# Three gated-unit products among the last scan heads, and the group norms of y·silu(z) rooted per token as columns

### What is the reference?

```python
def _mixer(n, w_in, ...):
    glu_in, z, xbc, dt_raw, gate_in = jnp.split(n @ w_in, cuts, axis=-1)
    u_a, u_b = jnp.split(glu_in, 2, axis=-1)
    u = u_a * jax.nn.sigmoid(u_b)                      # gated unit, 1024 wide
    u = jax.nn.silu(_layernorm(_causal_dwconv(u, cv_dw_w, cv_dw_b), cv_ln_g, cv_ln_b))  # 31 taps
    y_cv = u @ w_cv_out
    ...
    y = _ssd(xh, dt, a, bm, cm)                        # 32 heads of 64
    y = y + d_skip.astype(f32)[:, None] * xh
    y = y.reshape(bsz, seq, D_INNER).astype(n.dtype) * jax.nn.silu(z)     # D_INNER = 2048
    gs = D_INNER // SSM_GROUPS                         # 4 groups of 512
    y = _rmsnorm(y.reshape(bsz, seq, SSM_GROUPS, gs), ssm_norm_g.reshape(SSM_GROUPS, gs))
    y_ssm = y.reshape(bsz, seq, D_INNER) @ w_ssm_out
    g_cv, g_ssm = jnp.split(jax.nn.sigmoid(gate_in), 2, axis=-1)
    return (g_cv * y_cv + g_ssm * y_ssm) @ w_mix_out
```

### What was edited?

Two things are changed together.

1. The first three gated-unit products (chunk 0 both halves, chunk 1 first half) are issued after pairs 12, 13 and 14 of the scan, into banks 0 to 2. The other 13 follow after the last pair as before. Each product now waits for its own slab; before, the two slabs of a block of four chunks were waited for together.
2. In the group norm of y·silu(z) TensorE sums the squares into four columns (tokens on the partitions, 128x4), ScalarE takes the root of 128x4, VectorE the reciprocal of 128x4, and TensorE spreads the four columns over 512 tokens and all partitions with four 128x128 products with the identity (`group_spread`). VectorE scales straight from that PSUM bank. The reciprocal comes at steps 6, 10, 14 and 18 of `z_step` and the scaling at steps 9, 13, 17 and 21; before, both came at steps 7, 11, 15 and 19. The sums and spreads have a bank for each group (3, 4, 5, 7), and the waits of the gate and SSM products on RSTD become waits on the scalings that read these banks.

```diff
--- before.py
+++ after.py
@@ -173,6 +173,8 @@
         RMEAN, VSUM = TAIL[:, 3072:3584], TAIL[:, 3584:4096]
         ZQ, ZACC = v3(TAIL[:, 8192:9728], T), v3(TAIL[:, 9728:10752], T)
         SPARE = sb("SPARE", 4)
+        ZROOT = sb("ZROOT", NT)[:, :]
+        Z_BANK = (3, 4, 5, 7)
         CVT, VBT = (ap.rearrange("p (q k t) -> p q k t", q=4, k=4) for ap in (S0[:, 4096:8192], S1[:, 0:4096]))
         MIX57 = (v3(TAIL[:, 9216:9728], 256), v3(TAIL[:, 10240:10752], 256), v3(S1[:, 0:512], 256))
         MIXU = (v3(TAIL[:, 9728:10240], 256), v3(TAIL[:, 8192:9728], 768)[:, :, 0:256], v3(S1[:, 512:1024], 256))
@@ -421,7 +423,7 @@
             for t in range(NT):
                 m = pe.transpose(PS[:, 3, 72 * t:72 * t + 72], LGT[0:72, P * t:P * t + P], ident[0:72, 0:72])
             m.then_inc(S("router_product"), 1)
-            pe.wait_ge(S("rstd_root"), 7)
+            pe.wait_ge(S("rstd_root"), 3)
             for t in range(NT):
                 m = mm(PS[:, 7, t:t + 1], RSTD[0:1, P * t:P * t + P], ones[0:1, 0:1], True, True)
             m.then_inc(S("router_product"), 1)
@@ -514,7 +516,7 @@
             pe_second(pe, mm, stats)
 
         def act_moe(act, squares_done, root):
-            act.wait_ge(S("rstd_used"), 7)
+            act.wait_ge(S("rstd_used"), 3)
             act.dma_start(POSI, a["positions_2"].to_broadcast([P, T])).then_inc(S("pos_landed"), 16)
             for j in range(4):
                 act.dma_start(PCOL[32 * j:32 * j + 32, :], a["inv_freq"].rearrange("(f o) -> f o", o=1)) \
@@ -694,7 +696,7 @@
 
 
         SLAB2 = NSLAB1 + 3 * (NEXP // 2)
-        SQB, RTB = 24, 8
+        SQB, RTB = 24, 4
         SQL, RTL, PJL, MGL, MPL, EARLY = 15, 8, 31, 32, 28, 4
         W_KC, W_KW, W_NZ = 4 * 512 + 512, 4 * 512 + 512 + 512, 3352
         SBQ, SBK = v3(S0[:, 0:2048], T), v3(S0[:, 2048:4096], T)
@@ -2082,7 +2084,7 @@
                 acc, c = ZACC[:, g % 2, :], 4 * g
                 pool.wait_ge(S("zsq_ready"), c + 2)
                 if g >= 2:
-                    pool.wait_ge(S("zsum"), g - 1)
+                    pool.wait_ge(S("zsum"), 2 * (g - 2) + 1)
                 pool.tensor_tensor(acc, ZQ[:, c % 3, :], ZQ[:, (c + 1) % 3, :], ALU.add).then_inc(S("zsq_used"), 2)
                 for k in (c + 2, c + 3):
                     pool.wait_ge(S("zsq_ready"), k + 1)
@@ -2113,7 +2115,7 @@
 
             mix_matrix_sums(0)
             pool.wait_ge(S("vsq_ready"), 2)
-            pool.wait_ge(S("zsum"), 4)
+            pool.wait_ge(S("zsum"), 7)
             pool.tensor_tensor(ZACC[:, 0, :], ZQ[:, 0, :], ZQ[:, 1, :], ALU.add).then_inc(S("vsq_used"), 2)
             for k in range(2, KD):
                 pool.wait_ge(S("vsq_ready"), k + 1)
@@ -2292,29 +2294,46 @@
             pe.wait_ge(S("scalar_milestone"), AFTER["cums_copied"] + 2)
             group_cb(0)
             group_cb(1)
+            def glu_bank(n, half):
+
+                return (0, 1, 2)[2 * n + half] if 2 * n + half < EARLY_GLU else 2 * (n % 4) + half
+
+            def glu_product(n, half):
+                landed(pe, GL0 + 2 * (n // 4) + half)
+                w = v3(slot(GL0 + 2 * (n // 4) + half), 512)
+                for k in range(KD):
+                    m = mm(PS[:, glu_bank(n, half), :], w[:, k, P * (n % 4):P * (n % 4) + P], nT[:, k, :], k == 0, k == KD - 1)
+                m.then_inc(S("chunk_product"), 1)
+
+            EARLY_GLU = 3
             for c in range(KI):
                 pair_y(c)
                 if c % 4 == 3 and c < 8:
                     group_cb(c // 4 + 2)
+                if KI - 4 <= c < KI - 4 + EARLY_GLU:
+                    glu_product((c - KI + 4) // 2, (c - KI + 4) % 2)
 
             pe.wait_ge(S("m_ready"), HEADS)
             pe.wait_ge(S("y_out"), KI)
-            for cb in range(2):
-                landed(pe, GL0 + 2 * cb)
-                landed(pe, GL0 + 2 * cb + 1)
-                for j in range(4):
-                    n = 4 * cb + j
-                    if n >= 4:
-                        pe.wait_ge(S("u_ready"), n - 3)
-                    for half in range(2):
-                        w = v3(slot(GL0 + 2 * cb + half), 512)
-                        for k in range(KD):
-                            m = mm(PS[:, 2 * (n % 4) + half, :], w[:, k, P * j:P * j + P], nT[:, k, :], k == 0, k == KD - 1)
-                        m.then_inc(S("chunk_product"), 1)
+            for n in range(KD):
+                if n >= 4:
+                    pe.wait_ge(S("u_ready"), n - 3)
+                for half in range(2):
+                    if 2 * n + half >= EARLY_GLU:
+                        glu_product(n, half)
 
             def group_sum(g):
                 pe.wait_ge(S("zsq_used"), 4 * g + 4)
-                mm(PS[:, 3 + g % 2, :], ones[:, :], ZACC[:, g % 2, :], True, True).then_inc(S("zsum"), 1)
+                for t in range(NT):
+                    m = mm(PS[:, Z_BANK[g], t:t + 1], ZACC[:, g % 2, P * t:P * t + P], ones[:, 0:1], True, True)
+                m.then_inc(S("zsum"), 1)
+
+            def group_spread(g):
+
+                pe.wait_ge(S("zroot"), 2 * g + 2)
+                for t in range(NT):
+                    m = mm(PS[:, Z_BANK[g], P * t:P * t + P], ZROOT[:, t:t + 1].to_broadcast([P, P]), ident[:, :], True, True)
+                m.then_inc(S("zsum"), 1)
 
             pe.wait_ge(S("u_ready"), 7)
             for c in range(KI):
@@ -2326,9 +2345,9 @@
                     m = mm(PS[:, c % 3, :], w[:, k, P * (c % 4):P * (c % 4) + P], nT[:, k, :], k == 0, k == KD - 1)
                 m.then_inc(S("chunk_product"), 1)
                 if c % 4 == 2 and c > 4:
-                    if c // 4 >= 3:
-                        pe.wait_ge(S("rstd_root"), 1 + c // 4 - 2)
                     group_sum(c // 4 - 1)
+                if c % 4 == 0 and c > 4:
+                    group_spread(c // 4 - 2)
 
             pe.wait_ge(S("z_silu"), KI)
 
@@ -2340,23 +2359,28 @@
                     for j in range(4):
                         if cb:
                             pe.wait_ge(S("gate_sig"), j + 1)
+                        elif j == 1:
+                            group_spread(2)
                         elif j == 2:
-                            pe.wait_ge(S("rstd_root"), 1 + 2)
+                            pe.wait_ge(S("u_ready"), KD)
                             group_sum(3)
                         elif j == 3:
-                            pe.wait_ge(S("rstd_root"), 1 + 3)
+                            pe.wait_ge(S("norm_scaled"), AFTER["yn_ready"] + 4)
                         for k in range(KD):
                             m = mm(PS[:, j, :], w[:, k, P * j:P * j + P], nT[:, k, :], k == 0, k == KD - 1)
                         m.then_inc(S("gate_product"), 1)
+                    if cb == 0:
+                        group_spread(3)
                     for kh in range(2):
                         landed(pe, SSM_AT[cb, kh])
                         w = v3(slot(SSM_AT[cb, kh]), 512)
-                        pe.wait_ge(S("rstd_root"), 1 + 4)
                         pe.wait_ge(S("norm_scaled"), AFTER["yn_ready"] + 8 * kh + 8)
                         pe.wait_ge(S("u_ready"), KD)
                         for j in range(4):
                             if cb and kh == 0:
                                 pe.wait_ge(S("mix_ready"), j + 1)
+                            elif kh == 0 and j in (1, 3):
+                                pe.wait_ge(S("norm_scaled"), AFTER["yn_ready"] + (12 if j == 1 else 16))
                             for k in range(KD):
                                 m = mm(PS[:, 4 + j, :], w[:, k, P * j:P * j + P], XS[:, 8 * kh + k, :],
                                        kh == 0 and k == 0, kh == 1 and k == KD - 1)
@@ -2438,6 +2462,10 @@
                 sq[0] += 1
 
             roots = [0]
+
+            def group_root(g):
+                act.wait_ge(S("zsum"), 2 * g + 1)
+                act.activation(ZROOT, PS[:, Z_BANK[g], 0:NT], ACT.Sqrt, bias=EPSC[:, 0:1], scale=1.0 / 512).then_inc(S("zroot"), 1)
 
             def root(bank, n, count, sums="square_used", bias=EPSC[:, 0:1]):
 
@@ -2526,8 +2554,8 @@
                         act.wait_ge(S("zsq_used"), c - 3)
                     act.activation(ZQ[:, (c - 1) % 3, :], XS[:, c - 1, :], ACT.Square).then_inc(S("zsq_ready"), 1)
                     if c >= 6 and c % 4 == 2:
-                        root(3 + (c // 4 - 1) % 2, 512, c // 4, "zsum")
-            root(4, 512, 4, "zsum")
+                        group_root(c // 4 - 1)
+            group_root(3)
             for n in range(KD):
                 act.wait_ge(S("gate_product"), n + 1)
                 if n >= 4:
@@ -2763,13 +2791,18 @@
                 if c < KI:
                     dve.wait_ge(S("z_silu"), c + 1)
                     dve.tensor_tensor(XS[:, c, :], XS[:, c, :], ZS[:, c % 2, :], ALU.mult).then_inc(S("yz_ready"), 1)
-                if c >= 7 and c % 4 == 3:
-                    g = (c - 7) // 4
-                    rstd()
```

(14 more changed lines are left out.)

### Where does the old version spend its time?

One profiled execution on the slowest core, in us unless ns is written; L12 is line 12 of the kernel. 1 busy time (PEld: TensorE's weight loads), 2 busy tenths in 40 slices (PEclk: granted clock), 3 DMA queues, 4 the chain that ended last, 5 costly groups with the idle time before them and its releaser, 6 DMA issues.

```text
span 3137.9 us, 41713 instructions
## 1 busy us (share of the span) xinstructions
PE 2619.7 (83%) x14981; PEld 1558.5 (50%) x14982; DVE 1249.3 (40%) x2243; ACT 753.2 (24%) x1366; POOL 657.4 (21%) x675
## 2 busy tenths in 40 slices
PE   7996999999957666666666666999899999998998
PEld 3444444447842222222222222667558877755687
DVE  3558599415550000000000004752474538235544
ACT  3127012102121111111111111224553113165420
POOL 1005002103430000000000003221065451203642
PEclk9998999999979888888888887999999999988999
DMA  8346222233347999999999996231002223200030
GB/s 235 116 160 222 81 81 75 86 134 107 139 166 315 424 424 425 425 425 425 424 425 424 424 425 234 77 126 55 1 1 81 81 82 122 81 27 1 19 116 27
DMA packets 126996, 605.48 MB, mean 193 GB/s; under 512 B 16436, under 2 KB 27284, under 8 KB 101284
## 3 DMA queue, kind: packets, MB, share of 16 engines
q1 hardware_dynamic: 111776, 581.58, 46.5%
q0 software_dynamic: 12192, 17.53, 2.2%
q10 hardware_dynamic: 2916, 4.85, 0.4%
HBM read 588.73 MB, written 15.11 MB: 192 GB/s over the span
## 4 chain that ended last, share of the span: by engine, by line
PE 61%; DMA 24%; DVE 10%; ACT 2%; issue 2%; SPq 1%; POOL 0%; DVEq 0%; ACTq 0%; POOLq 0%
PE PS L2130 32%; DMA S<-in_w 22%; PE PS L1915 21%; PE PS L985 6%; DVE S L2794 3%; PE PS L1235 1%; DVE TAIL L727 1%; DVE TAIL L1656 1%; DMA ring<-in_w_ada 0%; SPq L350 0%; DMA TAIL<-decay_rows 0%; DVE RSTD L1612 0%; DVE TAIL L2722 0%; DVE S L1699 0%; DVE PS L1795 0%
## 5 line engine op out<-in xcount | busy, mean ns | idle before, releaser
L2130 PE MATMUL PS<-nT,ring 128*128 128x512 f32 x1248 | 552.2, 601 | 16.3 <-ACT TAIL L2522 8.5
L2130 PE MATMUL PS<-S 128*32 128x256 f32 (+3 forms) x3328 | 356.6, 547 | 154.6 <-DMA S<-in_w 133.3
L2130 PE MATMUL PS<-ring,S 128*32 128x256 f32 (+3 forms) x3400 | 341.4, 542 | 161.9 <-DMA ring<-in_w 121.2
L2130 PEld LDWEIGHTS PS<-nT,ring 128*128 128x128 f32 x1248 | 237.7, 193 | 310.3 <-issue 291.3
L2130 PEld LDWEIGHTS PS<-ring,S 128*32 128x32 f32 (+1 forms) x3400 | 142.7, 129 | 334.0 <-issue 302.1
L669 DVE TENSOR_TENSOR S<-S,PS 128x128 f32<-128x128 f32 x65 | 18.7, 288 | 711.5 <-ACT S L561 711.5
L2130 PEld LDWEIGHTS PS<-S 128*32 128x32 f32 (+1 forms) x3328 | 138.0, 133 | 325.0 <-issue 278.1
L410 POOL DMA_DIRECT2D expert_rows<-S x65 | 45.0, 693 | 950.6 <-ACT S L564 876.3
L2794 DVE SCALAR_TENSOR_TENSOR S<-S,COL 128x512 f32<-128x512 f32 x240 | 169.1, 778 | 0.1
L1945 POOL TENSOR_TENSOR S<-ring 128x512 f32<-128x512 f32 (+1 forms) x49 | 57.1, 1165 | 526.7 <-PE PS L1915 264.9
L1915 PE MATMUL PS<-S 128*128 128x256 f32 x712 | 165.1, 379 | 0.0
(11 more groups left out here) (450 smaller groups left out, 3850.1 us busy)
## 6 DMA issues: line engine op xcount, KB each, us to landing
ring<-in_w SPq DMA_DIRECT2D x96, 2048.0 KB, 21.6
S<-in_w SPq DMA_DIRECT2D x96, 2048.0 KB, 21.6
ring<-in_w_in SPq DMA_DIRECT2D x40, 2048.0 KB, 7.8
ring<-in_w_ada SPq DMA_DIRECT2D x12, 2048.0 KB, 12.6
TAIL<-decay_rows SPq DMA_DIRECT2D x20, 640.0 KB, 5.4
expert_rows<-S POOLq DMA_DIRECT2D x65, 128.0 KB, 10.4
ring<-in_w_ssm_out SPq DMA_DIRECT2D x4, 2048.0 KB, 8.2
ring<-in_cmp_w SPq DMA_DIRECT2D x4, 2048.0 KB, 8.3
```

Of the source, the lines that this page charges most:

```text
L2130: return pe.matmul(o, l, r, start=start, stop=stop)
```

### How fast was the old version?

| what | value |
|---|---|
| time, median of 3 | 3143.2 us (3135.19 to 3144.11) |
| time of the profiled execution | 3139.57 us |
| its span in the profile | 3137.9 us |
| mean granted TensorE clock | 0.931 |
| busy: TensorE / VectorE / ScalarE / GpSimd | 2619.7 (83%) / 1249.3 (40%) / 753.2 (24%) / 657.4 us (21%) |
| chain that ended last, by engine | PE 61%; DMA 24%; DVE 10%; ACT 2% |
| last scan heads, gated unit | to 319 us, 319 to 431 us of the span |
| z products, then gate and SSM products | 431 to 551 us, from 551 us |

### Faster or slower?

Change in run time: -0.42%.

The kernel after takes 3130.66 us, median of 15 runs (3124.68 to 3136.51), against 3144.11 us of the kernel before (3135.19 to 3149.88) beside it: a ratio of 0.9958, 95% interval 0.9948 to 0.9968, so 13 us or 0.42% less. The span of the profiled execution went from 3137.9 to 3124.7 us.

The account below looks back on a forecast made before the run. The chain was taken to run over TensorE, so only its time from about 305 us on counts. Heads 5.5, slabs 1.1 and norms 0.4 us make 7 us sooner, about 3136 us, with 3127 to 3144 for 8 in 10.

Parts of the forecast that it names:

- a change within 0.3%: Whole kernel: the time stays within 0.3% of the kernel before, chance 0.61; faster by over 0.3% had 0.30, slower 0.09.
- What bounds the stretch: From the last heads to the gate products: only TensorE's time from about 305 us counts; what follows shifts as a whole.
- The products among the heads: Last three pairs: three products, 20.7 us, hide 4.0 us of idle time and perhaps 1.5 us of a slow pair: 5.5 us.
- the change of slabs: Gated unit: the 1.12 us piece between slabs should go, since the second slab is needed one product later.
- Those products at a low clock, the way to slower: Last heads: early products take 13.8 us instead of 6.9 each, costing 20.7 us, ending near 3157 us; slower had chance 0.09.
- The group norms, net 0.4 us: z to SSM products: gate products start 3.5 us sooner, two spreads and a sum behind give back 3.1 us; net 0.4.
- that z step 6.7 us sooner: VectorE before the gate products: two of four dropped 3.34 us reciprocals lie ahead of this z step, making it 6.7 us sooner.
- The work given to TensorE: Norms: spreads of 1.4 us each, sums some 0.3 us longer; 3.7 us ahead of the wait, 3.1 us behind it.
- The wait itself: Before the gate products: last z product ends at 546.7 us, gate products start one activation later, near 548; before, 8.55 us.

### Why the prediction's direction was right and its size half of what was measured

The kernel went from 3144.11 to 3130.66 us, 13 us faster (0.42%), where 7 us were forecast. The time lies inside the range given, 3127 to 3144 us, but that range was wide enough for twice the forecast gain; the greater chance, 0.61, was on a change within 0.3%, and it was larger. The 13 us have two causes, and each part was measured alone. The small group norms, the greater one, made the stretch up to the products with `w_ssm_out` 7.5 us shorter. Three products of the gated unit among the last scan heads made it 3.9 to 6.7 us shorter, by which execution of the old heads they are compared with. With the norms the wait of TensorE before the gate products fell from 8.55 to 0.69 us, and with it went 2.9 us of slow products behind the wait; what they cost TensorE is 3.4 us.

**What bounds the stretch: right.** The forecast counted only TensorE's time from 305 us on and said that everything later shifts as a whole. From the first product with `w_ssm_out` on, before and after agree within 0.5 us to the end of the program.

**The products among the heads: the mechanism was right, and the closeness of the size is in part luck.** Forecast were 5.5 us at the heads and 1.1 us at the change of slabs. Against the very execution from which the idle time was read the heads gave 5.1 us, the slabs 1.1 us (that piece is gone from the chain), and with this part alone 6.7 us were measured. The reasoning was that 20.6 us of products do not fit into 4 us of idle time, so only the idle time is hidden, and some clock. It held, and it also tells why the gain is not one number: behind pair 12 the old heads left TensorE idle for 4.0 us with 1.8 us lost to a slow pair in one execution, and for 2.8 and 4.4 us without a slow pair in two others, where the gain is 2.3 and 3.9 us. Each time it is the idle time and the clock that were there to be filled, less 0.5 to 0.8 us.

**Those products at a low clock, the way to slower: did not happen.** Each took 7.13 us in all three traces that have them. In the kernel after the granted clock was 1.00 from 303 us on, though the pair that ended at 302.6 us had taken 3.92 us, at 0.50 from 299 to 301. With the early products alone the clock came back only as the pair just ahead of them ended.

**The group norms, net 0.4 us: this is the step that failed.** Measured were 7.5 us for the norms alone, and 6.8 us with the early products in both kernels. The mechanism was named rightly, two long reciprocals on VectorE ahead of the z step that TensorE waits for: with four reciprocals of 128x512 put back into the kernel after, and nothing else, the stretch took 7.0 us longer. The forecast had that z step 6.7 us sooner; with the early products in both kernels it came 7.0 us sooner. The reciprocals are 5.7 of these, and a part of the rest is something that the forecast did not name: the scaling of the second group, 2.74 us, moved behind that step. Three terms of the sum were mis-sized:

- The work given to TensorE was put at 6.8 us and took 3.4. A spread, four 128x128 products, was sized at 1.4 us by products of the scan and took 0.89; a sum into four columns was taken as 0.3 us longer than the one it replaces and took 0.81 instead of 0.85 us. The row used for the estimate, 14 records in 2.46 us, says 128x128, but the timeline merges records and names the first form: the seven products of `group_cb` under it are of 128, 256 and 384 columns, 1280 columns in all where 7 x 128 = 896 were read, at the full clock (granted 1.00 from 281.6 to 284). By columns, one 128x512 product being 0.85 us, four of 128 come to 0.85 us, which is close to what was measured.
- The low clock behind the wait was not counted at all, 2.9 us. The row with the wait of 8.55 us also gave 16.90 us for 32 records, where four products of the same kind later took 13.74 for two: the loss stood in the very row that was quoted. With a filler product in the wait of the kernel before, the two gate products took 13.83 instead of 16.74 us while they started at the same point. The Trainium skill, "TensorE: Matmul & The Clock Gate", section "What's actually happening", has the idle array at 1.2 GHz and lets it return to 2.4 GHz only after sustained work; the trace agrees, with 1.00 granted while products ran up to 543 us, 0.50 from 548 us, within the wait, to 557, in the middle of the first product behind it, and 1.00 from then on.
- The wait itself was put at 1.3 us afterwards and was 0.69, another 0.6 us.

0.4 + 3.4 + 2.9 + 0.6 = 7.3 us, which is what is left for the norms in the kernel after when the rest is taken from the whole: 13.65 us at the first product with `w_ssm_out`, less 5.1 for the heads, 1.1 for the slabs and 0.2 from before the change acts.

**Why VectorE's time counted here though it is busy for 40% of the program.** From 431 to 551 us it was busy for 119.85 of 120 us with taps, z steps and norms, and TensorE could run ahead only by the two buffers of silu(z) and the three banks of z. The z step of chunk 13 ended at 546.9 us; behind it ScalarE still had a square, a root and two loads of its function table of 1.28 us each to do before the last silu, and TensorE waited until 551.5 us. In the kernel after that z step comes early enough for all this to be over when the last z product is there. An order with the last silu ahead of the root was not tried. A reciprocal of 128x512 took 3.34 us there, the one of 128x4 takes 0.17. The Trainium skill, "VectorE: DVE Perf Modes", section "First, the fixed hardware budget", says that the reciprocal is an iterative division in the pipe; the trace shows a long instruction, with 3.34 us against 0.68 us of a multiplication of the same 128x512.

### What carries over to other kernels?

A long wait of TensorE can have two prices: the wait, and the products behind it at half the clock. Compare the product behind the wait with the same product elsewhere before the wait is sized; here it was a third more on top of the wait. Where a statistic is one value per token, hold it with tokens on the partitions: the reciprocal took 0.17 us there for 3.34, and four small products of 0.89 us bring it back. The root gained little, 0.26 us for 0.69, since its two table loads of 1.28 us stay. Work moved between other work is worth the idle time that it fills, here 2 to 5 of 20.6 us. Where that idle time differs from one execution to the next, read more than one trace before the gain is sized.

### What did the runs show of the hardware that was not expected?

- The clock of TensorE was lost by a wait of 3.58 us (0.50 behind it, one product of 9.89 instead of 7.13 us, 2.8 us) nearly as dearly as by one of 8.55 us (2.9 us). Waits of 1.66 and of 0.69 us at the same place left it at 1.00. The length of the one wait does not settle it: among the scan heads a wait of 3.39 us left the clock at 1.00 (the pair behind it took 2.39 us, in the kernel with the filler), and behind one of 2.54 us it was 0.56 (the pair took 4.20 us, in the kernel before).
- Four 128x128 float32 products whose weights are one column broadcast over 128 take 0.89 us, nearly as long as one 128x512 product (0.85 us from start to start), and four products of a single column with full 128x128 weights take 0.81 us: so in the latter the columns do not set the time. That the weight loads do is likely and was not tried.
